# Routed experts ranked by load on chip, and given 128, 64 or 32 slots each

**Profile.** One profiled execution on the slowest core, in us unless ns is written; L12 is line 12 of the kernel. 1 busy time (PEld: TensorE's weight loads), 2 busy tenths in 40 slices (PEclk: granted clock), 3 DMA queues, 4 the chain that ended last, 5 costly groups with the idle time before them and its releaser, 6 DMA issues.

```text
span 1863.3 us, 23871 instructions
## 1 busy us (share of the span) xinstructions
PE 1760.0 (94%) x8530; PEld 993.4 (53%) x8531; DVE 561.3 (30%) x1116; ACT 401.2 (22%) x788; POOL 67.1 (4%) x209
## 2 busy tenths in 40 slices
PE   4999989799999999999979999897999999999996
PEld 2767775454444444444457788544444444444443
DVE  1412175432222222222244215734222222222223
ACT  1023252111111111111121323412111111111111
POOL 0111100000200000000000000000011000000000
PEclk8999999899999999999989999998999999999998
DMA  9886621449999999999757543123999999999991
GB/s 362 280 296 249 223 91 45 141 158 409 409 408 410 410 409 410 410 409 407 283 169 247 202 158 128 54 68 119 362 408 408 410 410 409 409 409 409 408 402 75
DMA packets 184219, 553.44 MB, mean 297 GB/s; under 512 B 19408, under 2 KB 64696, under 8 KB 180048
## 3 DMA queue, kind: packets, MB, share of 16 engines
q1 hardware_dynamic: 170640, 506.64, 71.2%
q0 software_dynamic: 8064, 42.00, 5.8%
q10 hardware_dynamic: 5440, 3.80, 0.7%
HBM read 551.33 MB, written 1.05 MB: 296 GB/s over the span
## 4 chain that ended last, share of the span: by engine, by line
PE 86%; DVE 6%; DMA 4%; ACT 2%; issue 2%; ACTq 0%; DVEq 0%
PE pb L1523 26%; PE pb L1580 13%; PE pb L1484 9%; PE pb L1534 8%; PE pb L1591 7%; PE pb L1478 5%; PE pb L1739 4%; PE pb L1416 2%; DMA ada_w<-in_ada_w 2%; PE pb L1500 1%; PE pb L1546 1%; PE pb L1553 1%; DMA rw<-in_router_w 1%; PE pb L1567 1%; PE pb L1750 1%
## 5 line engine op out<-in xcount | busy, mean ns | idle before, releaser
L1523 PE MATMUL pb<-ring,xe 128*64 128x512 f32 x1632 | 372.3, 598 | 0.0
L1580 PE MATMUL pb<-ring,hidT 128*64 128x512 f32 x1088 | 248.4, 597 | 7.0
L1484 PE MATMUL pb<-hT,ring 128*128 128x256 f32 x1024 | 231.8, 386 | 6.0 <-DVE pcol L1003 6.0
L1484 PEld LDWEIGHTS pb<-hT,ring 128*128 128x128 f32 x1024 | 195.8, 193 | 47.8 <-issue 17.2
L1523 PEld LDWEIGHTS pb<-ring,xe 128*64 128x64 f32 x1632 | 108.3, 136 | 204.9 <-issue 204.9
L937 DVE SCALAR_TENSOR_TENSOR h<-sg,wslot,pb 128x256 f32<-128x256 f32 x68 | 32.7, 481 | 530.6 <-ACT sg L526 504.5
L1534 PE MATMUL pb<-pick,xthi 128*128 128x256 f32 x576 | 156.7, 306 | 1.7 <-issue 1.7
L526 ACT ACTIVATE sg<-pb 128x256 f32<-128x256 f32 x72 | 27.4, 384 | 606.0 <-PE pb L1523 582.3
L976 DVE TENSOR_TENSOR ylo<-pb,yhi 128x512 fp32r<-128x512 f32 x136 | 94.0, 692 | 204.3 <-ACT yhi L549 204.3
L1580 PEld LDWEIGHTS pb<-ring,hidT 128*64 128x64 f32 x1088 | 86.0, 136 | 123.5 <-issue 123.5
L1534 PE MATMUL pb<-pick,xtlo 128*128 128x256 f32 x576 | 142.8, 281 | 0.0
(11 more groups left out here) (315 smaller groups left out, 1496.5 us busy)
## 6 DMA issues: line engine op xcount, KB each, us to landing
ring<-in_exp_down SPq DMA_DIRECT2D x136, 1024.0 KB, 12.7
ring<-in_exp_gate SPq DMA_DIRECT2D x204, 512.0 KB, 11.2
ring<-in_exp_up SPq DMA_DIRECT2D x204, 512.0 KB, 12.8
ring<-in_w_in SPq DMA_DIRECT2D x44, 1024.0 KB, 5.7
ada_w<-in_ada_w POOLq DMA_DIRECT2D x40, 1024.0 KB, 7.6
ada_w<-in_exp_gate SPq DMA_DIRECT2D x68, 512.0 KB, 11.3
ada_w<-in_exp_up SPq DMA_DIRECT2D x68, 512.0 KB, 12.9
ring<-in_w_out SPq DMA_DIRECT2D x16, 1024.0 KB, 5.0
```

The lines of the kernel that those rows point to most:

```text
L1484: ins = M(bank[:, T * c:T * c + T], w, hT[:, k, :], start=k == 0, stop=k == KD - 1)
L1523: ins = M(pb[4][rows, :], xe[:, q // 2, kk, cols], w[:, :, k, :], start=kk == 0, stop=kk == KD - 1)
L1580: ins = M(pb[6 + half][rows, :], hidT[:, 0, P * hc + ROOM * side:P * hc + ROOM * side + ROOM], pair_slot(which, 4 + side)[:, c:c + 512], s ...
```

**Old kernel.**

- measured, median of 3: 1871.37 us
- profiled execution, its own time: 1865.21 us
- its span: 1863.3 us
- PE busy: 1760.0 us (94%)
- DVE busy: 561.3 us (30%)
- ACT busy: 401.2 us (22%)
- moved by DMA: 553.44 MB, mean 297 GB/s
- mean granted TensorE clock: 0.972
- chain that ended last: PE 86%, DVE 6%, DMA 4%

**Reference program.**

```python
scores = jax.nn.sigmoid((tokens @ router_w).astype(jnp.float32))
sel = scores + router_bias.astype(jnp.float32)
# best 4 of 8 groups by the sum of their two best, then the 8 best experts in them
_, idx = lax.top_k(jnp.where(expert_mask, sel, MASK_SCORE), TOP_K)
w = jnp.take_along_axis(scores, idx, axis=1)
w = w / jnp.sum(w, axis=-1, keepdims=True) * ROUTED_SCALE
...
return swiglu(xb, exp_gate[e], exp_up[e], exp_down[e]) * wt[:, None]
```

**Modification.** The experts are ranked by token count on chip. The first four expert numbers stay where they are, in two pairs, so that their weights can be read before routing is known. Of the other 60, the 8 with most tokens go alone, with 128 slots; the next 20 in pairs with 64 slots each; the last 32 in fours with 32 slots and 32 columns of TensorE each. The steps run in that order, 28 in all, and the weights of a step still go through the 12 buffers, now as a stream of 192 units. What exceeds an expert's slots goes into visits as before, in chunks of 64. The ranking sorts by count with ties by number, as a permutation matrix by which `chosen`, the scores, the counts and the expert numbers are permuted with matmuls. SyncE reads the expert number of each position from `order_ids`. The loops over steps are unrolled.

```diff
-VISITS = 32
-EXTRA = 3 * E
+VISITS = 40
+CHUNKS = 4
+EXTRA = CHUNKS * E
...
+FIXED = 4
+CLASSES = {1: (FIXED, 8), 2: (FIXED + 8, 20), 4: (FIXED + 28, 32)}
+ORDER = (2, 2) + (1,) * 8 + (2,) * 10 + (4,) * 8
...
+UNITS_OF = [[("gate_up", side, half) for half in range(2) for side in range(n)] + [("down", side, 0) for side in range(n)]
+            for n, _ in STEPS]
...
+            def stream_free(l, g):
+
+                if g >= SETS:
+                    j, kind, _, half = STREAM[g - SETS]
+                    steps_done(j + 1, kind, half)
...
+            def expert_at(l, pos):
+                at = order_ids[0:1, pos:pos + 1] if isinstance(pos, int) else order_ids[0:1, bass.ds(pos, 1)]
+                return l * E + sp.value_load(at, min_val=0, max_val=E - 1)
...
-                with sp.Fori(1, PAIRS // 2) as r:
-                    pair_units(l, 2 * r, 0)
-                    pair_units(l, 2 * r + 1, 1)
+                stream_units(l, range(RING, 2 * RING), fixed[1])
+                stream_units(l, range(3, RING), fixed[0])
+                sp.wait_ge(S["chosen"], 5)
+                sp.sem_inc(slots_taken, 1)
+                for j in range(FIXED // 2, N_STEPS):
+                    n, pos = STEPS[j]
+                    experts = [expert_at(l, pos + side) for side in range(n)]
+                    stream_units(l, range(FIRST_UNIT[j], FIRST_UNIT[j] + 3 * n), experts)
...
+                dve.wait_ge(S["placed"], 1)
+                link(V.tensor_copy(key_col[:, 0:1], pb[7][:, E:E + 1]))
+                link(V.scalar_tensor_tensor(key[:, 0, :], pb[7][:, 0:E], float(E), tie_row, ALU.mult, ALU.add))
+                link(V.scalar_tensor_tensor(key_col[:, 1:2], key_col[:, 0:1], float(E), tie_col, ALU.mult, ALU.add))
+                link(V.tensor_scalar(key[:, 1, :], key[:, 0, :], key_col[:, 1:2], None, ALU.is_gt))
+                link(V.tensor_reduce(key_col[:, 2:3], key[:, 1, :], AXL.X, ALU.add))
+                own(V.tensor_scalar(perm[:, :], iota[:, 0:E], key_col[:, 2:3], None, ALU.is_equal), S["chosen"], 3)
...
-            def pair_gate_up(j, q, half):
+            def step_gate_up(j, q, half, n, slots):
...
+                room = SLOTS // n
                 for k in range(4):
                     kk = 4 * half + k
-                    for side in range(2):
...
+                    for side in range(n):
+                        at = SLOTS * (q % 2) + room * side
+                        w = slots[n * half + side].rearrange("p (g k c) -> p g k c", g=2, k=4)
+                        ins = M(pb[4][room * side:room * side + room, :], xe[:, q // 2, kk, at:at + room], w[:, :, k, :],
                                 start=kk == 0, stop=kk == KD - 1)
...
                 shared_gate_up(l, 0)
+                pe.wait_ge(S["scores"], 1)
+                pe.wait_ge(S["chosen"], 2)
+                for t in range(TT):
+                    M(pb[7][:, 0:E], ones[:, :], chosen[:, t, :], start=t == 0, stop=t == TT - 1)
+                for t in range(TT):
+                    for half in range(2):
+                        M(pb[7][E * half:E * half + E, E:E + 1], chosen[:, t, :], ones[:, 0:1], start=t == 0, stop=t == TT - 1)
+                for t in range(TT):
+                    ins = TR(pb[6][:, P * t:P * t + P], both[:, t, :, :].rearrange("p i e -> p (i e)"), ident[:, :])
+                ins.then_inc(S["placed"], 1)
                 shared_gate_up(l, 1)
...
+                pe.wait_ge(S["chosen"], 3)
+                pe.wait_ge(S["xt_ready"], 5)
+                for part in range(2):
+                    rows = slice(E * part, E * part + E)
+                    for t in range(TT):
+                        c = E * (TT * part + t)
+                        M(pb[6 + part][:, c:c + E], bothT[rows, chunk(t)], perm[rows, :], start=True, stop=True)
+                M(pb[6][0:1, 4 * E:5 * E], number[0:E, :], perm[0:E, :], start=True, stop=True)
+                M(pb[6][:, 5 * E:6 * E], key_col[0:E, 0:1].broadcast_to([E, P]), perm[0:E, :], start=True,
+                  stop=True).then_inc(S["placed"], 1)
+                pe.wait_ge(S["chosen"], 4)
+                pe.wait_ge(S["wts"], TT)
```

More of the change, by code:

```diff
@@ L88, with plan, capacity @@
 ROOM = SLOTS // 2
-VISITS = 32
-EXTRA = 3 * E
+VISITS = 40
+CHUNKS = 4
+EXTRA = CHUNKS * E
 COLS = E + VISITS + 4
 PAIR_UNITS = (("gate_up", 0, 0), ("gate_up", 1, 0), ("gate_up", 0, 1), ("gate_up", 1, 1), ("down", 0, 0), ("down", 1, 0))
-PAIRS = E // 2
-assert len(PAIR_UNITS) == RING
+SETS = 2 * RING
+FIXED = 4
+CLASSES = {1: (FIXED, 8), 2: (FIXED + 8, 20), 4: (FIXED + 28, 32)}
+ORDER = (2, 2) + (1,) * 8 + (2,) * 10 + (4,) * 8
+def plan():
+    at = {n: first for n, (first, _) in CLASSES.items()}
+    steps = []
+    for j, n in enumerate(ORDER):
+        if j < FIXED // 2:
+            steps.append((n, n * j))
+        else:
+            steps.append((n, at[n]))
+            at[n] += n
+    assert all(at[n] == first + count for n, (first, count) in CLASSES.items())
+    return steps
+STEPS = plan()
+N_STEPS = len(STEPS)
+assert N_STEPS % 4 == 0 and sum(n for n, _ in STEPS) == E
+def capacity(pos):
+    return next(SLOTS // n for n, first in STEPS if first <= pos < first + n)
+UNITS_OF = [[("gate_up", side, half) for half in range(2) for side in range(n)] + [("down", side, 0) for side in range(n)]
+            for n, _ in STEPS]
+STREAM = [(j, *unit) for j, units in enumerate(UNITS_OF) for unit in units]
+FIRST_UNIT = [sum(map(len, UNITS_OF[:j])) for j in range(N_STEPS)]
+assert len(STREAM) % SETS == 0 and STEPS[-1][0] == 4
 def used(u):
@@ L148, in weight_of @@
     r = u - U_MOE
-    gate_up = 0 <= r < 2 or r >= 3 and PAIR_UNITS[(r - 3) % 6][0] == "gate_up"
+    gate_up = 0 <= r < 2 or r >= 3 and STREAM[SETS * ((r - 3) // RING) + (r - 3) % RING][1] == "gate_up"
     return 0 if u in PADS else 32 if gate_up else 16
@@ L194, in build @@
         negr = sb("negr", [P], fp32r)
-        consts = sb("consts", [4 * P + 64 + EXTRA + 6])
+        consts = sb("consts", [4 * P + 64 + EXTRA + 6 + 2 * E + 2])
         ident, tri, neg, ones = (consts[:, P * i:P * i + P] for i in range(4))
-        lt8, iota, sel4, sel2 = (consts[:, 4 * P + at:4 * P + at + n]
-                                 for at, n in ((0, 64), (64, EXTRA), (64 + EXTRA, 4), (68 + EXTRA, 2)))
+        lt8, iota, sel4, sel2, tie_row, cap_row, tie_col, number = (
+            consts[:, 4 * P + at:4 * P + at + n] for at, n in (
+                (0, 64), (64, EXTRA), (64 + EXTRA, 4), (68 + EXTRA, 2), (70 + EXTRA, E), (70 + EXTRA + E, E),
+                (70 + EXTRA + 2 * E, 1), (71 + EXTRA + 2 * E, 1)))
         gates = sb("gates", [D])
@@ L265, in build @@
         rep = sb("rep", [TT, E], stack=moe)
-        chosen = sb("chosen", [TT, E], stack=moe)
+        both = sb("both", [TT, 2, E], stack=moe)
+        bothT = sb("bothT", [T], stack=moe)
+        chosen, scored = both[:, :, 0, :], both[:, :, 1, :]
+        chosen_s = sb("chosen_s", [TT, E], stack=moe)
+        perm = sb("perm", [E], stack=moe)
+        key = sb("key", [2, E], stack=moe)
+        key_col = sb("key_col", [3], stack=moe)
+        order_ids = sb("order_ids", [E], uint32, moe)
         wts = sb("wts", [TT, COLS], stack=moe)
@@ L328, in pair_slot, with stream_slot, wait_stream @@
             return ring[:, q, :] if which == 0 else ada_w[:, q, :] if q < ADA_BUFS else ring2[:, q - ADA_BUFS, :]
+        def stream_slot(g):
+            return pair_slot(g % SETS // RING, g % RING)
+        def wait_stream(eng, l, g):
+            which, q = g % SETS // RING, g % RING
+            if which:
+                total = [32 if unit[1] == "gate_up" else 16 for unit in STREAM[RING + q::SETS]]
+                eng.wait_ge(full2[q], l * sum(total) + sum(total[:g // SETS + 1]))
+            else:
+                wait_unit(eng, l, U_MOE + 3 + RING * (g // SETS) + q)
         def wait_unit(eng, l, u, it=0):
@@ L407, in down_slot @@
                 sp.dma_start(slot.rearrange("p (k c) -> p k c", k=2), down).then_inc(done, 16)
[L409 to L417, removed]
-                    else:
[L419 to L424, removed]
+            def stream_free(l, g):
+                if g >= SETS:
+                    j, kind, _, half = STREAM[g - SETS]
+                    steps_done(j + 1, kind, half)
+                elif g >= RING:
+                    wait_pe_unit(sp, l, U_OUT + 7)
+                    if g == SETS - 1:
+                        sp.wait_ge(S["x_mid"], 4)
+                    sp.sem_inc(slots_taken, 1)
+                else:
+                    slot_free(l, U_MOE + 3 + g)
@@ new lines, in stream_units @@
+            def stream_units(l, gs, experts):
+                for g in gs:
+                    j, kind, side, half = STREAM[g]
+                    e = experts[side]
+                    stream_free(l, g)
+                    done = (full2 if g % SETS >= RING else full)[g % RING]
+                    if kind == "gate_up":
```

(173 more changed lines are left out.)

38 lines of the change are left out of this document (16 added, 22 removed).

**Estimate beforehand.** The prediction took TensorE and DMA as nearly coinciding limits in the experts' phase. Uneven bytes moved each layer's end from 941 to 943 us; with 4.5 us of ranking, +6 to +7 us per layer gave 1884 us, range 1864 to 1922.

**Effect.** Slower: a run takes 1.2% more time than it did.

The changed kernel takes 1890.91 us (median of four runs, 1887.53 to 1895.63), against 1870.57 us for the kernel before in the same job: a ratio of 1.0117, 95% interval 1.0086 to 1.0148, so 20 us slower.

What follows compares the result with a forecast made beforehand.

Steps and rivals of the forecast that it cites:

- The step count and the visits: Experts' phase: 28 steps a layer if no expert overflows; at least one remaining group of visits, 31 us of DMA, given 35%.
- A lone expert costs TensorE as much as a pair: Lone steps: one expert was assumed to occupy TensorE as long as a pair, 15.77 us, while bringing 3.15 MB, 7.7 us.
- DMA gains its lead first, then idles for five of the eight lone steps, 40 us: Lone steps: DMA first fills the 12 buffers ahead, then stands idle for about five of eight steps, 40 us.
- 4 were summed: Ten pairs after the lone steps: with full buffers DMA keeps TensorE's pace and loses about 4 us more.
- The end of the layer's experts at 943 us, without the ranking: Fours: the remaining 85 loads take 2.56 us each, end at 939, last down projection at 943, against 941 before.
- The middle of the sum: End of the ten pairs, at 721 us: some 107 of 192 loads have landed by then.
- 2 were summed: Experts' phase per layer, without the ranking: last down projection ends at 943 us, where before it ended at 941.
- The ranking at 4.5 us per layer: Ahead of the first gather: ranking adds transposes, matmuls and DVE hops, about 4.5 us per layer.
- The case for a gain: Lone steps: DMA idles much less, reading ahead; 20 us per layer of saved bytes survive, 1845 us; faster given 0.15.

**Why the prediction was right, and where its sum was off.**

The forecast was slower, 1884 us in a range of 1864 to 1922; 1890.91 us was measured. The direction and the mechanism held; some terms of the sum were off, and partly against each other. A load below is 1 MiB and fills one of the 12 weight buffers; a layer has 192 of them, 3 per expert.

**The main cause.** The change takes six steps per layer off TensorE and 12.6 MB off the weight stream, but orders the steps so that the 12 weight buffers of 1 MiB cannot even out the bytes. A step with one expert alone occupies TensorE for 15.1 us, nearly as long as a step with two (15.7), and needs 3.15 MB; a step with four experts needs 12.6 MB, 31 us of DMA. With all lone experts first, DMA filled its buffers and then ran at 224 GB/s instead of 409 (50 us lost in 110); with all fours last, it could not make this up, and TensorE stood waiting, busy 68% of the time. That this is the cause is shown by the order alone: with lone experts and fours in turn, and everything else kept, the kernel took 1788.7 us, 102 us less than with the lone experts first and the fours last. With seven of the eight fours ahead of the pairs and the lone experts it took 1855.2 us.

**The step count and the visits: right.** There were 28 steps per layer, and no expert had more tokens than its slots, so no weights were read a second time; at least one such group of extra steps had been given 35%. The steps were saved, and TensorE did not set the end.

**A lone expert costs TensorE as much as a pair: right**, and so does a four: 3.67, 3.65 and 3.64 us for the down projection of one, two and four experts. With half of the fours' bytes left unread, TensorE was 95% busy in the fours, a four took 16.5 us instead of 30.8, and the kernel took 1699.8 us, so the 32-column tiles did not cost the time.

**DMA gains its lead first, then idles for five of the eight lone steps, 40 us: the mechanism right, the start wrong, the size too small.** DMA had most of its lead already when the lone steps began. The changed kernel loads the second pair ahead of the buffers that the shared expert still holds, and moved 344 GB/s from 360 to 380 us, where the kernel before moved 119; from 400 to 420 us it moved only 92 GB/s, before the first buffer came free. In the lone steps it then lost 50 us in the 110 from 450 to 560 us, and in the ten pairs behind them 8 us, where 4 were summed (387 GB/s from 566.4 to 723.6 us). By the count of loads below this moves the end of the layer little, since what counts there is how much has landed when the fours begin, and full buffers are full either way; that is argued from the count, and no run shows it by itself.

**The end of the layer's experts at 943 us, without the ranking: too early, and this is the term that was mis-sized.** The last down projection ended at 956.8 us. Of the 14 us, about 4.5 came from ahead of the experts in this profiled execution and 3.0 from the ranking. The middle of the sum held: it had 107 of 192 loads landed when the pairs end; the lone steps were shorter (15.1 us, not 15.8), the pairs ended at about 723.6 us, and counted back from the last landing by the bytes moved, about 105 loads had landed then, and 107 about 5 us later, which is when the sum, moved by these 7.5 us, has them. What the sum lacked lies behind it. The last load landed about 3.5 us later than its bytes alone say: DMA fell from 409 to 298 GB/s from 945 to 948 us and to 67 GB/s from 948 to 951.2, and only then did the wait end; why the last bytes came so slowly stays open. And the last projection took 5.34 us instead of 3.65, at a granted clock of 0.68 (6.36 us in the second layer). By the medians the change cost 20.3 us, the ranking 4.2 of it, so the experts' phase came to (20.3 - 4.2) / 2 = 8 us per layer where 2 were summed. With the ranking kept and all experts in pairs the experts took within 0.5 us of the time before, in both layers, so the 8 us belong to the new steps and their order. In the profiled execution the second layer's phase grew more than the first's, 11.4 us against 8.1; why was not followed further.

**The ranking at 4.5 us per layer: too large.** The stretch from the router's matmuls to the first gather grew by 3.0 us in the first layer and, without the shared expert's slower down projection, by 3.3 in the second. With the ranking kept and all experts in pairs the kernel took 1871.9 us against 1867.7 before, 4 us for both layers.

**The case for a gain,** that DMA idles much less in the lone steps and 20 us per layer of the saved bytes survive (1845 us), did not come in this order. Its price was not spelled out: 20 us per layer off 1871, with 4.5 back for the ranking, gives 1840 us. With lone experts and fours in turn the gain is 40 us per layer (1788.7 us against 1867.7 before), more than the 31 us of the saved bytes. Before, TensorE set the pace with 34 x 15.77 = 536 us of steps per layer; in turn, the stream sets it with 192 x 2.56 = 492 us, and the first layer's experts took 492 us from the first gather to the last down projection. So TensorE's six saved steps counted too.

**What to carry to other kernels.**

Where weights stream through a fixed number of buffers, work out for every prefix of the steps how many bytes have been needed and how long the engine takes; here a saving in steps and bytes counted only where the buffers could bridge the difference. Try steps short in bytes and steps heavy in bytes in turn. Before giving up a change that came out slower, look for slices in which the limiting resource is at half rate while the other is full, and for slices where it is the other way round: the two can be paired by an order.

**What the runs showed of the hardware.**

Four fp32 matmuls on 32 columns each, side by side, ran as fast as one on 128 columns (3.64 us for 32 instructions, 3.67 for 8).

TensorE's clock fell when the engine waited for DMA. In the fours, where it was busy 68% of the time, the mean granted clock was 0.79, a mix of its two levels, 1.2 and 2.4 GHz; in the lone steps and pairs it was 1.00. In the first layer's last four TensorE waited 3.8, 3.1 and 2.6 us for weights; the last down projection then ran at a mean granted clock of 0.68 and took 5.34 us, 1.7 us more than at the full clock. The Trainium skill ("TensorE: Matmul & The Clock Gate", What's actually happening) says that the throttled state is the default and that activity lifts it. By that rule a step paced by DMA loses part of its matmul time too, and the trace agrees: 0.79 against 1.00 with half the bytes. Here it cost time mainly at the end of each layer, since in the rest of the fours DMA set the pace at 409 GB/s.

From issue to landing a down matrix took 12.7 us (median) before; after the change it took 4.9 us in the lone steps and 17.9 us in the fours. The short time was no gain: DMA moved 224 GB/s then, and 409 in the fours.
